# Output projection chunks dealt out among retention's small products, and constant products in the waits of two norms

## What was changed

The 24 later attention products are handed out by a counter: 3 before retention, 2 after each half of its intra products, 2 between the halves of its inter products, 1 before the decode turning, and the rest between pairs of the end-state products. These now stand ahead of the turning of the prompt part; the own-state products go to bank 5, are no longer held back for the group norm, and have a step of their own for ScalarE's copy; the decode-state products still wait for the gating of the decode part (ret_gated[1]). The wait for the copy of the own state moves from the second SwiGLU to tensor_last. work_on issues products of constant tiles into a free bank: 12 before the first gate product of the second SwiGLU, 6 between LN3's sums and its sums of squares. Nothing reads their result.

```diff
--- before.py
+++ after.py
@@ -1140,7 +1140,7 @@
         self.tensor_steps = Steps(core, "mx_tensor_steps", (
             "scored", "scored", "p_turned", "keys_turned", "p_turned", "ret_scored", "att_done", "dec_half_scored", "dec_scored",
             "att_turned", "dec_ret_half", "dec_ret_done", "dec_p_turned", "dec_att_done", "dec_att_turned", "ret_half", "ret_done",
-            "ret_turned1", "ret_turned0", "ends_done", "projected", "projected", "projected"))
+            "ret_turned1", "own_ended", "ends_done", "ret_turned0", "projected", "projected", "projected"))
         self.scalar_steps = Steps(core, "mx_scalar_steps", (
             "keys_copied", "q_rows_copied", "v_turned_copied", "v_turned_copied", "exped", "silu_done", "exped", "p_copied",
             "keys_copied", "p_copied", "dec_exped", "att_copied", "dec_ret_copied", "dec_p_copied", "dec_p_copied", "dec_att_scaled",
@@ -1309,22 +1309,26 @@
                                start=t == 1 and pair == 0, stop=True, skip_group_check=t > 1 or pair > 0)
         mm.then_inc(self.state_added, 1)
 
-    def end_products(self, pe):
-
-        pe.wait_ge(self.k_seq_scaled, PASSES * SEQS)
-
-        pe.wait_ge(self.gn[0], self.GN_STEPS)
-        pe.wait_ge(self.ret_gated[1], 1)
-        for h in range(2):
-            d = slice(HD * h, HD * h + HD)
-            for pair in range(PAIRS):
-                c = slice(HD * (2 * pair + h), HD * (2 * pair + h) + HD)
-                pe.matmul(self.core.banks[0][d, HD * pair:HD * pair + HD], self.k_two[:, 0, c], self.v_two[:, 0, c],
-                          start=True, stop=True)
-                for s in range(SEQS):
-                    e = HD * (SEQS * pair + s)
-                    mm = pe.matmul(self.core.banks[3][d, e:e + HD], self.k_seq[:, s, c], self.v_two[:, 1, c], start=True, stop=True)
-        mm.then_inc(self.tensor_steps.semaphore, 1)
+    def end_own(self, pe, h, pairs):
+
+        d = slice(HD * h, HD * h + HD)
+        for pair in pairs:
+            c = slice(HD * (2 * pair + h), HD * (2 * pair + h) + HD)
+            mm = pe.matmul(self.core.banks[5][d, HD * pair:HD * pair + HD], self.k_two[:, 0, c], self.v_two[:, 0, c],
+                           start=True, stop=True)
+        if h == 1 and pair == PAIRS - 1:
+            mm.then_inc(self.tensor_steps.semaphore, 1)
+
+    def end_decode(self, pe, h, pairs):
+
+        d = slice(HD * h, HD * h + HD)
+        for pair in pairs:
+            c = slice(HD * (2 * pair + h), HD * (2 * pair + h) + HD)
+            for s in range(SEQS):
+                e = HD * (SEQS * pair + s)
+                mm = pe.matmul(self.core.banks[3][d, e:e + HD], self.k_seq[:, s, c], self.v_two[:, 1, c], start=True, stop=True)
+        if h == 1 and pair == PAIRS - 1:
+            mm.then_inc(self.tensor_steps.semaphore, 1)
 
     def turn_keys(self, pe, ps, done):
 
@@ -1491,7 +1495,7 @@
         pe.transpose(self.core.banks[2][:, 0:P], self.o_dec[:, :, :].rearrange("p k e -> p (k e)"), self.ident)\
             .then_inc(self.tensor_steps.semaphore, 1)
 
-    def retain(self, pe):
+    def retain(self, pe, project):
 
         pe.wait_ge(self.masked, 2)
         pe.wait_ge(self.k_scaled, PASSES * TILES - 1)
@@ -1503,11 +1507,12 @@
             for t in range(PAIRS):
                 pe.matmul(out[:, head(t, h)], self.p_ret[:, PAIRS * h + t, :], self.v_two[:, 0, head(t, h)],
                           start=h == 0 and t == 0, stop=True, skip_group_check=h > 0 or t > 0)
+            project(2)
         pe.wait_ge(self.state_copied, 2)
         for h in range(2):
             d = slice(HD * h, HD * h + HD)
             if h == 1:
-
+                project(2)
                 pe.wait_ge(*self.tensor_steps.done("ret_half"))
             for t in range(PAIRS):
                 mm = pe.matmul(out[:, head(t, h)], self.q_decay[d, t, 0:P], self.state_start[d, t, :],
@@ -1578,20 +1583,36 @@
         pe.wait_ge(*self.scalar_steps.done("att_copied"))
         pe.wait_ge(*self.scalar_steps.done("dec_att_copied", KVH))
         pe.wait_ge(self.state_copied, 1)
-        for c in range(KT):
-            self.multiply_out(pe, PAIRS, c)
+        chunks = [(k, c) for k in range(PAIRS, KT) for c in range(KT)]
+
+        def project(count):
+            for _ in range(count):
+                self.multiply_out(pe, *chunks.pop(0))
+
+        project(KT)
         self.add_state(pe, 1, TILES - 1)
-        self.retain(pe)
+        project(3)
+        self.retain(pe, project)
+        project(1)
         self.turn_retention(pe, 1)
-        for k in range(PAIRS + 1, KT):
-            for c in range(KT):
-                self.multiply_out(pe, k, c)
+        pe.wait_ge(self.k_seq_scaled, PASSES * SEQS)
+        for h in range(2):
+            for pair in range(0, PAIRS, 2):
+                self.end_own(pe, h, (pair, pair + 1))
+                project(1)
+        pe.wait_ge(self.ret_gated[1], 1)
+        for h in range(2):
+            for pair in range(PAIRS):
+                self.end_decode(pe, h, (pair,))
+                if chunks:
+                    project(1)
+        project(len(chunks))
         self.turn_retention(pe, 0)
-        self.end_products(pe)
 
     def tensor_last(self, pe, norm, filled):
 
         pe.wait_ge(filled, 2)
+        pe.wait_ge(*self.scalar_steps.done("kv_own_copied"))
         pe.wait_ge(self.ret_gated[1], 1)
         pe.wait_ge(self.ret_gated[0], 1)
         for chunks in CHUNK_GROUPS:
@@ -1672,8 +1693,8 @@
 
     def copy_own_state(self, act):
 
-        act.wait_ge(*self.tensor_steps.done("ends_done"))
-        act.activation(self.kv_own[:, :, :].rearrange("p t e -> p (t e)"), self.core.banks[0][:, 0:PAIRS * HD], ACT.Copy)\
+        act.wait_ge(*self.tensor_steps.done("own_ended"))
+        act.activation(self.kv_own[:, :, :].rearrange("p t e -> p (t e)"), self.core.banks[5][:, 0:PAIRS * HD], ACT.Copy)\
             .then_inc(self.scalar_steps.semaphore, 1)
 
     def scale_decode_attention(self, act):
@@ -2228,8 +2249,8 @@
         sp.wait_ge(mix.kv_projected, PASSES * TILES)
         for f in range(SLOTS - 1):
             self.load(sp, f)
+        sp.wait_ge(*mix.tensor_steps.done("ends_done"))
         sp.wait_ge(mix.ret_gated[0], 1)
-        sp.wait_ge(*mix.tensor_steps.done("ends_done"))
         self.load(sp, SLOTS - 1)
         mix.store_states(sp)
         for f in range(SLOTS, FT):
@@ -2245,6 +2266,11 @@
 
 
 
+    def work_on(self, pe, times):
+
+        for _ in range(times):
+            pe.matmul(self.core.banks[1][:, 0:P], self.minus_mean, self.minus_share, start=True, stop=True)
+
     def gpsimd(self, pool):
         pool.memset(self.minus_mean, -1.0 / D_MODEL).then_inc(self.filled, 1)
         pool.memset(self.minus_share, -1.0 / (P * len(CHUNK_GROUPS[0]))).then_inc(self.filled, 1)
@@ -2274,7 +2300,7 @@
         return mm
 
     def tensor(self, pe):
-        pe.wait_ge(*self.mix.scalar_steps.done("kv_own_copied"))
+        self.work_on(pe, 12)
         for f in range(FT):
             if f == 1:
 
@@ -2289,6 +2315,7 @@
             if n:
                 self.norm3.sum(pe, n - 1)
         self.norm3.sum(pe, n)
+        self.work_on(pe, 6)
         for n in range(len(CHUNK_GROUPS)):
             self.norm3.sum_squares(pe, n)
 
```

## The computation

```python
def _decoder_layer(x, ...):
    x = _layer_norm(DN_ALPHA * x + 0.5 * _swiglu(x, f1g, f1u, f1d), ln_g[0], ln_b[0])
    m, s_new, new_k, new_v = _mixer(x, w_in, w_out, gn_w, sinks, ret_state, k_buf, v_buf)
    x = _layer_norm(DN_ALPHA * x + m, ln_g[1], ln_b[1])
    x = _layer_norm(DN_ALPHA * x + 0.5 * _swiglu(x, f2g, f2u, f2d), ln_g[2], ln_b[2])
def _mixer(...):
    rq, rk, rv, rg, sq, sk, sv = _project_in(h, w_in)
    o_ret, s_new = _retention(rq, rk, rv, s0, RET_CHUNK)     # intra + inter, and the end state
    o_swa = _swa_prompt(sq, sk, sv, sinks)
    y_ret = jax.nn.silu(rg) * _head_group_norm(o_ret, gn_w)
    merged = jnp.concatenate([y_ret, o_swa], axis=-1)
    return merged @ w_out, s_new, new_k, new_v
```

## The kernel as it stood

| what | value |
|---|---|
| time, median of 3 runs | 992.66 us (990.96 to 993.45) |
| the profiled execution | 991.56 us, span 990.0 us (core 5, the slowest) |
| spans of cores 0 to 7 | 989.1, 990.0, 989.5, 986.8, 988.5, 990.0, 986.7, 989.5 us |
| TensorE busy | 959.3 us (97%) |
| granted clock 843.5 to 854.5 us, cores 0 to 7 | 0.79, 0.84, 0.84, 0.88, 0.87, 0.73, 0.89, 0.84 |
| granted clock 815.3 to 820 us, cores 0 to 7 | 1.00, 0.69, 0.64, 1.00, 0.91, 0.51, 1.00, 0.66 |

### Its profile

The page is one execution under the profiler, slowest core; times in us unless marked ns, Lnnn a source line. Parts: engine busy times, 40 slices in busy tenths (PEclk is TensorE's granted clock), DMA queues, the critical chain, the costliest instruction groups (busy, mean ns, idle before and its releaser), DMA issues.

```text
span 990.0 us, 13961 instructions; the slowest of 8 cores (986.7 to 990.0 us)
## 1 busy us (share of the span) xinstructions
PE 959.3 (97%) x5158; PEld 822.8 (83%) x5158; DVE 491.1 (50%) x560; ACT 286.1 (29%) x376; POOL 420.2 (42%) x189
## 2 busy tenths in 40 slices
PE   5999999999999999999999999999999999999996
PEld 4788888888888888887888888878898889999995
DVE  3975775765865756749294382476132214200003
ACT  4522323323233233234433353233133111100002
POOL 2486766766775775749475384200240000000000
PEclk9999999999999999999999999999999998899999
DMA  8343544535445445499975875003574029577700
GB/s 258 108 150 110 213 149 146 208 124 180 174 145 191 152 167 192 149 261 286 304 222 194 253 222 170 1 1 107 188 236 145 1 95 327 189 277 274 260 1 24
DMA packets 47912, 169.60 MB, mean 171 GB/s; under 512 B 4319, under 2 KB 4967, under 8 KB 41959
## 3 DMA queue, kind: packets, MB, share of 16 engines
q1 hardware_dynamic: 47847, 168.72, 51.2%
HBM read 134.82 MB, written 33.88 MB: 170 GB/s over the span
## 4 chain that ended last, share of the span: by engine, by line
PE 94%; DVE 2%; DMA 2%; issue 1%; ACT 1%; SPq 0%; POOL 0%; DVEq 0%; ACTq 0%; POOLq 0%
PE bank L744 13%; PE bank L743 13%; PE bank L742 13%; PE bank L2264 9%; PE bank L821 6%; PE bank L822 6%; PE bank L823 6%; PE bank L2272 4%; PE bank L1360 3%; PE bank L1287 3%; PE bank L1289 3%; PE bank L1288 3%; PE bank L1536 2%; DMA x_raw<-x_in 2%; PE bank L732 1%
## 5 line engine op out<-in xcount | busy, mean ns | idle before, releaser
L633 POOL TENSOR_TENSOR f_w_low<-f_w_raw,f_w_hi 128x1024 fp32r<-128x1024 f32 x43 | 113.4, 2638 | 132.1 <-DVE f_s_raw L867 111.9
L683 POOL TENSOR_TENSOR f_right_low<-f_right_raw,f_right_hi 128x1024 fp32r<-128x1024 f32 x35 | 101.9, 2926 | 63.2 <-ACT f_right_hi L537 63.2
L821 PE MATMUL bank<-f_right_hi,f_left_hi 128*128 128x512 f32 x280 | 109.0, 389 | 0.8 <-POOL f_right_low L683 0.8
L823 PE MATMUL bank<-f_right_low,f_left_hi 128*128 128x512 f32 x280 | 108.9, 389 | 0.0
L822 PE MATMUL bank<-f_right_hi,f_left_low 128*128 128x512 f32 x280 | 108.9, 389 | 0.0
L639 POOL TENSOR_TENSOR f_s_low<-f_s_raw,f_s_hi 128x1024 fp32r<-128x1024 f32 x40 | 106.0, 2650 | 0.0
L2264 PE MATMUL bank<-f_x,f_w 128*128 128x144 f32 x704 | 92.6, 292 | 3.2 <-DVE f_x L2061 3.2
L2264 PEld LDWEIGHTS bank<-f_x,f_w 128*128 128x128 f32 x704 | 90.6, 195 | 3.4 <-issue 3.4
L683 DVE TENSOR_TENSOR f_left_low<-f_left_raw,f_left_hi 128x1024 fp32r<-128x1024 f32 x35 | 74.2, 2151 | 28.2 <-ACT f_left_hi L537 28.2
L2325 DVE TENSOR_TENSOR f_h<-bank,f_silu 128x144 f32<-128x144 f32 x22 | 6.8, 308 | 118.9 <-PE bank L2264 114.9
L821 PEld LDWEIGHTS bank<-f_right_hi,f_left_hi 128*128 128x128 f32 x280 | 52.6, 188 | 12.1 <-issue 1.2
(11 more groups left out here) (308 smaller groups left out, 1904.6 us busy)
## 6 DMA issues: line engine op xcount, KB each, us to landing
f_w<-ffn_in SPq DMA_DIRECT2D x22, 1536.0 KB, 7.9
f_w_raw<-ffn_in SPq DMA_DIRECT2D x43, 512.0 KB, 4.6
h_rows<-f_h_full SPq DMA_DIRECT2D x22, 512.0 KB, 3.4
f_d_sums<-ffn_in SPq DMA_DIRECT2D x10, 1024.0 KB, 7.4
d_sums_rows<-f_d_sums SPq DMA_DIRECT2D x10, 1024.0 KB, 4.1
h_sums_rows<-f_h_sums SPq DMA_DIRECT2D x10, 1024.0 KB, 6.4
f_left_raw<-h_sums_rows SPq DMA_DIRECT2D x20, 512.0 KB, 4.8
f_right_raw<-d_sums_rows SPq DMA_DIRECT2D x20, 512.0 KB, 6.7
```

The lines of the kernel that those rows point to most:

```text
L633: pool.tensor_tensor(flat(b_.w_lo[s][j]), flat(raw), flat(b_.w_hi[s][j]).bitcast(F32), SUB)\
L683: engine.tensor_tensor(b_.lo[slot][j][:, :, :], b_.raw[slot][j][:, :, :], b_.hi[slot][j][:, :, :].bitcast(F32), SUB)\
L821: pe.matmul(out, h_hi[:, g, m], w_h[:, g, :], start=first and g == 0, stop=False, skip_group_check=name in MORE)
L823: mm = pe.matmul(out, h_hi[:, g, m], w_l[:, g, :], start=False, stop=last and g == 1, skip_group_check=name in MORE)
```

## On the chip

New time over old: 1.009, so slower.

Two executions of the changed kernel took 1001.49 and 1001.93 us, 1.009 times the kernel before (95% interval 1.007 to 1.011). The profiled execution, of 1001.49 us, has a span of 1000.0 us against 990.0 us. The predicted 990.0 us (987.3 to 992.3 us) missed.

What follows compares the result with a forecast made beforehand. TensorE, through its granted clock and waits, was taken to bound the kernel; 3 to 4.5 us less on cores 1, 2, 5 and 7, under 1 us on core 0, meant 1.5 to 3 us off: 990.0 us, range 987.3 to 992.3 us.

Steps and rivals of the forecast that it cites:

- The price of the alternation: Between group norm start and decode gating's end: products left there put at about 2.4 us, against 3.2 us for the gating.
- That full-width chunks dealt between retention's small products keep the clock up: In retention's products: dealing full-width products among them should keep the clock up; a core with the drop gains about 1.5 us.
- What a fall costs: Clock drop with retention's own inter products, on some cores only: said to cost core 5 about 3.5 us.
- wait for the prompt gating: Behind the prompt turning: with the end-state products moved ahead, nothing stands behind it and TensorE waits about 1 us more.
- strongest way to a loss: Clock still falls in retention, both new waits stay, constants do not hold it behind LN2: near 994 us; slower 0.08.
- both new waits: TensorE waiting about 1 us for the decode gating and about 1 us more behind the prompt turning.
- The wait of about 1 us for the decode gating: After the group norm begins: decode gating ends 3.2 us later, products between are about 2.4 us, so TensorE stands.
- The constant products ahead of the second SwiGLU: Behind LN2: constants fill some 2.6 us of the 3.2 us wait and hold the clock, giving 2 to 3 us per core.
- The constant products in the last norm: In LN3: the products change nothing, since the clock is already full there.
- Core 0 at 988.4 us: Core 0, without the drop: under 1 us less than 989.1 us, becoming the slowest core at about 988.4 us.

## Review

### Why the prediction was wrong

**The main cause.** 990.0 us were forecast, and the two executions took 1001.5 and 1001.9 us. The change sets the small end-state products (128x64 weights) and single chunks of the output projection (128x128 weights) in fine alternation. That made the stage from the first projection chunk to the gated half 21.7 us long on a core at full clock, against 16.35 us before, and 29.6 us on a core whose clock had fallen, against up to 19.6 us before. The slowest core was one of the latter, and its 10 us are the growth of the span from 990.0 to 1000.0 us. With the end-state products put back into one block behind the prompt turning, and all else of the change kept, the kernel took 988.3 us, 0.9961 times the kernel before; with the same products in two blocks at their new place it ran 0.9966 times as long. So the alternation, and not the place, makes the loss. With the alternation kept and retention's products put back in a row, the one execution that can be compared took 1002.4 us, and all eight spans lay between 995.9 and 1000.8 us.

**The price of the alternation: the term that was mis-sized.** The prediction took the end-state products and the chunks at the rates they had in rows of their own: about 2.4 us for what stands between the start of the group norm and the decode-state products. On core 0, at full clock, that measured 4.0 us (817.8 to 821.8 us). A unit of 4 small and 2 wide matmuls took 0.81 us at full clock in place of 0.48 us, and twelve units cost 4.0 us more at full clock. The weight loads stop at each change of width (0.15 and 0.06 us in the records), where in a row 32 loads ran in one piece, and with 20 of 24 changes taken out the stage was 3.76 us shorter. The Trainium skill, "TensorE: Matmul & The Clock Gate", section "Architectural detail: the array is 16× 32×32, not 1× 128×128", says that TensorE's queue can pull weight loads ahead of matmuls in flight; at these changes the trace shows a gap, and no run here shows why.

**That full-width chunks dealt between retention's small products keep the clock up: this step failed.** In the profiled execution the clock of cores 1, 4 and 7 fell all the same, 9.5 to 9.7 us into the stage, at the turning of the decode part just behind retention's products. The dealing may make a fall rarer: in the profiled executions 4 of 24 cores fell with it, 9 of 16 without it in the kernel before and in the one with the constants alone. With retention's products in a row and the alternation kept all eight fell. The counts are small, and chance is not ruled out.

**What a fall costs: a second term that was mis-sized.** The prediction gave a fall of the clock the size it had before, about 3.5 us (measured: 19.56 us against 16.35 us, 3.2 us). In the changed kernel it costs 7.9 us in the stage (29.59 - 21.72) and 2.0 us in the row behind it (6.12 us for 32 matmuls against 4.16 us). What stands behind the fall decides. In the kernel before, and with the end-state products in one block behind the prompt turning, a row of wide matmuls follows, and the clock was back before that row ended (at 822.2 us in a row from 817.7 to 826.0 us on core 5 before; after about 3.5 us on the one core that fell with one block). In the alternating stretch of the changed kernel it stayed at 0.50 until the next row, some 24 us, with TensorE busy 2.00 of every 2.00 us until the wait for the prompt gating. With retention's products in a row as well, a fall lasted 17 to 24 us on the cores read and ended on none of them inside the alternation. With the end-state products in two blocks no core's clock fell in the profiled execution, so whether blocks at that place would bring a fallen clock back is not shown. The Trainium skill, on the same page, section "A second HAM failure mode: psum-queue depth-cycling", tells of a kernel whose clock went to and fro between two levels because of short idle times between groups of matmuls. This case's trace differs from that: the records show no idle time in the alternation, and the clock did not go to and fro but stayed at 0.50 for some 24 us.

The prediction's strongest way to a loss was a clock that still falls, both new waits, and constants that do not hold the clock, at about 994 us. Of these only the fall and one wait came; the measured time lies beyond it because the price of the alternation and the length of the fall were missing from it.

**The waits.** The wait for the prompt gating was put at about 1 us and measured 1.18 us. The wait of about 1 us for the decode gating did not come: on core 4 the gating was done at 822.2 us, and TensorE, slowed by the alternation, reached the products behind it at 825.3 us; on core 0, at full clock, these were 821.0 and 821.8 us.

**The constant products ahead of the second SwiGLU: right.** 2 to 3 us were forecast. With the constants alone the kernel took 0.9975 times the time of before, and from the gated half to the end a core took 158.5 us in place of 160.8 us, 2.3 us less; the clock stayed at 1.00 through the second norm's wait. What the dealing inside retention adds to that is not shown: the 0.9961 without the alternation (0.9942 to 0.998) and the 0.9975 of the constants alone (0.9961 to 0.9989) overlap in their intervals. In the changed kernel core 0 has the same 158.5 us (988.9 - 830.4, against 989.1 - 828.2 = 160.9 us before). The slowest core lost that gain again, because its clock was still low when the gated half began.

**The constant products in the last norm: right.** They were to change nothing; from the end of its sums to the sums of squares it was 1.57 us before and 1.56 us after, at a clock that was already full.

**Core 0 at 988.4 us:** it came out at 988.9 us, but by chance. Its stage grew by 5.4 us where two waits of about 1 us each were forecast, and this was hidden because it began the stage 3.1 us earlier (808.7 us against 811.8 us).

### What to carry to other kernels

Fill gaps with work in rows, and keep products whose weights have another width in blocks of their own: a filler costs what it costs between the products it is put between, not what it cost in a row. Where TensorE's clock may fall, let a row of wide matmuls follow at once: it was back within about 3.5 to 6.9 us here, and after some 24 us in the alternation. Read every core, because the one that falls sets the time. Constant products in a wait of 3.2 us on another engine were worth 2.3 us here for 24 matmuls.

### What the runs showed of the hardware that was not expected

- The clock fell without an idle time in the records: in the changed kernel core 4 was busy 3.00 of 3.00 us from 815 to 818 us and 2.00 of 2.00 us in the next stretch, in which it fell.
- The same instructions kept a full clock full and did not bring a fallen one back: in the alternation of the changed kernel cores 0, 2, 3, 5 and 6 were at 1.00 from end to end, and cores 1, 4 and 7 at 0.50 from 820 to 836 us.
- A change between 128x64 and 128x128 weights cost about 0.17 to 0.19 us at full clock (4.0 us for 24 changes, 3.76 us for 20), while chunks dealt among retention's intra products, whose weights are 128x128 too, cost next to nothing: 8 of those matmuls took 0.84 us between chunks, and 16 took 1.93 us in a row. The end-state products differ from these in more than the width of their weights, and no run here takes that apart.
